# Four low halves of each hybrid layer made on GpSimd instead of VectorE

## The chip, the cores and the metric

The kernel runs on one core of a Trainium2 chip. The metric is the time of one execution on the device, in microseconds, and the number quoted for a kernel is the median of its runs. Five engines work beside each other: TensorE (PE, with its weight loads as PEld), VectorE (DVE), ScalarE (ACT), GpSimd (POOL) and SyncE (SP), which here issues the loads. Each takes its instructions in the order in which the program lists them, and waits between engines are counters (semaphores) that one engine raises and another waits for.

## What is computed

The reference runs two hybrid layers and then a second block on 256 tokens of width 1024. A hybrid layer is a feed-forward part, a mixing part, and a second feed-forward part. Only the mixing part of the two hybrid layers is touched. Cut to what matters:

```python
h = rmsnorm(x, mix_norm) @ w_in                  # 256 x 1024 @ 1024 x 3080
(a_q, a_k, a_v, b_q, b_k, b_v, i_q, i_k, i_w, c_q, c_kv, c_kr) = split_columns(h)
o_a = chunk_relpos_attention(a_q, a_k, a_v, a_rel_bias)               # 6 heads
o_b = dsa_attention(rope(b_q), rope(b_k), b_v, rope(i_q), rope(i_k), i_w)   # 5 heads, top 64 of the index scores
o_c = mla_attention(c_q, c_kv, c_kr, ...)                             # 5 heads
x = x + concatenate([o_a, o_b, o_c]) @ w_out     # 256 x 1024 @ 1024 x 1024
```

All of it is float32, and the products that carry the weights are made in three matmuls on split numbers: a number is its rounded high half plus a low half, and high x high, high x low and low x high are summed.

## The kernel before, in words

**Tiles.** All weights come in tiles, listed in `TILES` in the order of their use. SyncE loads a tile into a slot of RAW. ScalarE writes its rounded copy, the high half, into HIGH (line 276), and VectorE writes its low half, RAW minus HIGH, into LOWS (line 296). `tile_ready` makes TensorE wait until the low half is there. `highs` and `lows` are called at fixed places of ScalarE's and VectorE's programs and work a tile or two ahead: the call at one tile makes the half of the tile behind it (`FAR_HIGH`, `FAR_LOW`). So the low half of the tenth input tile (`in[9]`, 128x2240) is made by the call in front of the ninth, right behind the second block of index scores; those of the four output tiles (`out[0]` to `out[3]`, 128x2048 each) are made at the call for `in[10]` and at the calls `halves` 0, 1 and 2.

**The order of a hybrid layer** is one list, `ORDER`, that TensorE, VectorE and ScalarE each walk through, doing their part of each step. `prod p b` is the product of input tile p for token block b (24 matmuls of 128x280). `dots b` are the index dots of block b, from which VectorE makes the index scores (`index_scores`, lines 1114 to 1132: eight heads, each a TENSOR_SCALAR from a PSUM bank and an addition of two operands in BIG, line 1129). The second `dots` waits for the scores of the first, since it uses the same banks. `heads` are transposes. For each of 16 heads i of attention, `score i` is made on TensorE; VectorE takes the maxima of the rows (line 1205), ScalarE the exponentials (line 1280), and `norm i` on VectorE divides by the sums: two TENSOR_SCALAR on BIG, for token block 0 and 1 (line 1217). `probs i` on TensorE (line 1062) transposes the result and has to wait for `norm i`; `sum i` multiplies by the values, and its low half is made by VectorE in line 1224. `piece m b h` is a part of the output product and reads out[m // 2]. TensorE runs `score i+1` and `sum i-1` ahead of `probs i`, and up to i = 5 there is a product of an input tile or a group of transposes between them as well.

**GpSimd** has its own list for a layer, `hybrid_gpsimd`: it splits the relative biases (`bias_halves`, line 1317 for the subtraction), rotates the index queries and keys, the queries of the third attention, and last the queries and keys of the second attention (`rope`, lines 848 to 852, twice with 128x640, for token block 0 and 1). The last rotation waits for the product of the last input tile, and `heads 10 14` waits for it, by the semaphore `b_roped`.

Of the kernel before, what the change touches and what calls it, by code (L numbers as in the profile page):

```python
# [5 lines left out]
F32 = mybir.dt.float32  # L6
U32 = mybir.dt.uint32
F32R = mybir.dt.float32r
ALU = mybir.AluOpType
# [72 lines left out]
def build(nc, A, out):  # L82
    ctx = ExitStack()
    with ctx:
# [3 lines left out]
        def sig(name):  # L88
            return Signal(ctx.enter_context(nc.semaphore(name)))
# [46 lines left out]
        high_done, low_done = sig("high_done"), sig("low_done")  # L136
# [7 lines left out]
        TILES, tenant = [], [None] * NX  # L144
# [78 lines left out]
        def plan_second():  # L223
            wv = A["w_in_2"][0].rearrange("(k p) n -> p k n", p=128)
            got = {"in": []}
            for x, i in enumerate(ORDER2):
                got["in"].append(plan(wv[:, :, CUTS[i]:CUTS[i + 1]], (8, CUTS[i + 1] - CUTS[i]),
                                      bank_full.at(FILLED2[x]), 1, slots=NS - 1))
            got["out"] = plan_out(A["w_out_2"][0], 0, NS - 1)
            got["wq"] = [plan(query_source(j), (8, 256), query_done.at(j + 3), 1, split=False, slots=NS if j == 0 else NS - 1)  # L230
                         for j in (0, 4, 6)]
            return got

        FFN, HYB = [None] * 4, [None] * 2
# [3 lines left out]
            FFN[2 * l + 1] = plan_ffn(2 * l + 1)  # L238
        SECOND = plan_second()

        FAR_HIGH, FAR_LOW = [], []
# [34 lines left out]
        def lows(e, t):  # L278

            lows_upto(e, FAR_LOW[t.n])  # L280

        def lows_upto(e, n):
            while made["low"] < n:
                u = TILES[made["low"]]
                made["low"] += 1
                if u.split:
                    if u.n == 0:
                        e.wait_ge(first_high.sem, 1)
                        e.tensor_tensor(u.l[:, 0:4, :], u.raw[:, 0:4, :], u.h[:, 0:4, :].bitcast(F32),
                                        ALU.subtract).then_inc(*first_low.up())  # L290
                        e.wait_ge(high_done.sem, u.splits)
                        e.tensor_tensor(u.l[:, 4:8, :], u.raw[:, 4:8, :], u.h[:, 4:8, :].bitcast(F32),
                                        ALU.subtract).then_inc(*low_done.up())
                        continue
                    e.wait_ge(high_done.sem, u.splits)
                    e.tensor_tensor(u.l, u.raw, u.h.bitcast(F32), ALU.subtract).then_inc(*low_done.up())  # L296

        def tile_ready(e, t):

            e.wait_ge(low_done.sem, t.splits)  # L300

        def mm3(e, o, ls, rs, first=0, end=None):

# [343 lines left out]
        def ffn_vector(e, i):  # L647
# [9 lines left out]
            if i == 0:  # L657
                lows_upto(e, 1)
# [118 lines left out]
        iq_done, ik_done = sig("iq_done"), sig("ik_done")  # L777
        qc_done, kv_done, kc_done = sig("qc_done"), sig("kv_done"), sig("kc_done")
        dots_done, scored = sig("dots_done"), sig("scored")
        b_roped, selected, p_step = sig("b_roped"), sig("selected"), sig("p_step")  # L780
        heads_turned, heads_read = sig("heads_turned"), sig("heads_read")
        att_scored, att_shift, att_exp = sig("att_scored"), sig("att_shift"), sig("att_exp")
        att_turned, att_copied = sig("att_turned"), sig("att_copied")
# [56 lines left out]
        def rope(e, x, nh, d, b, off, rt):  # L840
            h = d // 2
            C = ROPE[:, b, off:off + d].unsqueeze(1).broadcast_to([128, nh, d])
            S1 = ROPE[:, b, off + d:off + d + h].unsqueeze(1).broadcast_to([128, nh, h])
            S2 = ROPE[:, b, off + d + h:off + 2 * d].unsqueeze(1).broadcast_to([128, nh, h])
            t1 = rt[0][:, 0:nh * d].rearrange("p (n d) -> p n d", d=d)
            t2 = rt[1][:, 0:nh * d].rearrange("p (n d) -> p n d", d=d)
            e.wait_ge(*p_step.last())
            e.tensor_tensor(t1, x, C, ALU.mult)
            e.tensor_tensor(t2[:, :, 0:h], x[:, :, h:d], S1, ALU.mult)
            e.tensor_tensor(t2[:, :, h:d], x[:, :, 0:h], S2, ALU.mult).then_inc(*p_step.up())  # L850
            e.wait_ge(*p_step.last())
            return e.tensor_tensor(x, t1, t2, ALU.add)
# [86 lines left out]
        def hybrid_tensor(e, l):  # L939
            t = HYB[l]  # L940
            base = NP * l
            turn_tensor(e, X, TURN_IN, updated(X_AFTER[f"hyb{l}"] - 8))
            for what, *a in ORDER:
                if what in ("begin", "prod"):
                    p, b = a
                    w, n = t["in"][p], 2 * p + b
# [35 lines left out]
                elif what == "uq":  # L982
                    w = t["uq"]
# [5 lines left out]
                elif what == "ukv":  # L989
                    w = t["ukv"]  # L990
# [10 lines left out]
                elif what == "dots":  # L1001
                    b = a[0]
# [10 lines left out]
                elif what == "heads":  # L1013
                    if a[0] == 0:
                        e.wait_ge(win_read.sem, 22 * l + 14)
                        e.wait_ge(kv_done.sem, 4 * l + 4)
                    elif a[0] == 4:
                        e.wait_ge(*kc_done.next())
                        e.wait_ge(scored.sem, 2 * l + 2)
                    elif a[0] == 10:  # L1020
                        e.wait_ge(*b_roped.next())
                    for g in range(*a):
                        if HEAD_BANKS[g] in HEAD_BANKS[:g]:
                            before = max(y for y in range(g) if HEAD_BANKS[y] == HEAD_BANKS[g])
# [1 line left out]
                        for x, src in enumerate(HEADS[g][1]):  # L1026
                            m = src.shape[1]
# [46 lines left out]
                elif what == "piece":  # L1074
                    m, b, h = a
                    w, s, q = t["out"][m // 2], slice(b * 128, (b + 1) * 128), slice(h * 512, (h + 1) * 512)
# [24 lines left out]
        def hybrid_vector(e, l):  # L1101
# [55 lines left out]
            for what, *a in ORDER:  # L1157
                if what == "prod":
# [7 lines left out]
                    if a == [3, 1]:  # L1166
# [5 lines left out]
                        x.then_inc(*latent_normed.up())  # L1172
                elif what == "latent_turn":
                    lows_upto(e, t["in"][5].n + 1)
                    e.wait_ge(*latent_turned.next())
                    for k in range(5):
# [122 lines left out]
        def hybrid_gpsimd(e, l):  # L1299
            e.wait_ge(rest_in.sem, 32)  # L1300
            e.wait_ge(bias_in.sem, 16 * (l + 1))
            e.memset(WB[64:128, :, 192:256], NEG).then_inc(*bias_masked.up())

            def bias_halves(views, heads, matrix, src):
                e.wait_ge(*bias_masked.last())
                e.tensor_copy(matrix, src)
                h = heads.start
                for v in views:
                    n = v.shape[1]
                    x = e.tensor_copy(v, WB[:, h:h + n, :])  # L1310
                    h += n
                x.then_inc(*bias_masked.up())
                e.wait_ge(*bias_masked.last())
                h = heads.start
                for v in views:
                    n = v.shape[1]
                    x = e.tensor_tensor(BIAS_LOW[:, h:h + n, :], WB[:, h:h + n, :], v.bitcast(F32), ALU.subtract)
                    h += n
                x.then_inc(*bias_masked.up())

            bias_halves(BIAS_HIGH[0:1], range(0, 3), J_R, J)
            e.wait_ge(win_read.sem, 22 * l + 8)
            for b in range(2):
                rope(e, H[:, b, 2112:2400].rearrange("p (n d) -> p n d", d=32), 9, 32, b, 128, RT).then_inc(*p_step.up())
                rope(e, H[:, b, 3048:3080].rearrange("p (n d) -> p n d", d=32), 1, 32, b, 128, RT).then_inc(*p_step.up())
            e.wait_ge(*p_step.last())
            for b in range(2):
                x = e.tensor_copy(IK[:, b, :, :], H[:, b, 2368:2400].unsqueeze(1).broadcast_to([128, 4, 32]))
            x.then_inc(*index_roped.up())
            e.wait_ge(qc_done.sem, 2 * l + 2)  # L1330
            for b in range(2):
                rope(e, QCV[:, b, :, 64:96], 5, 32, b, 128, RT_LATE).then_inc(*p_step.up())
            e.wait_ge(kv_done.sem, 4 * l + 4)
            for b in range(2):
                e.tensor_copy(KCV[:, b, :, 0:64], KVV[:, b, :, 0:64])
                x = e.tensor_copy(KCV[:, b, :, 64:96], H[:, b, 3048:3080].unsqueeze(1).broadcast_to([128, 5, 32]))
            x.then_inc(*kc_done.up())
            e.wait_ge(index_turned.sem, 2 * l + 2)
            e.wait_ge(latent_split.sem, l + 1)
            bias_halves(BIAS_HIGH[1:3], range(3, 6), IDENT_R, IDENT)  # L1340
            for b in range(2):
                e.wait_ge(win_read.sem, 22 * l + 21 + b)
                x = rope(e, H[:, b, 1152:1792].rearrange("p (n d) -> p n d", d=64), 10, 64, b, 0, RT_LATE)
                x.then_inc(*(b_roped if b else p_step).up())

# [1117 lines left out]
        for g in range(256):  # L2465
            if g in QUERY_AT and QUERY_AT[g][1]:
                u = QUERY_AT[g][0]
# [631 lines left out]
        def tensor(e):  # L3099
            setup_tensor(e)  # L3100
            ffn_tensor(e, 0)
            hybrid_tensor(e, 0)
            ffn_tensor(e, 1)
            ffn_tensor(e, 2)
            hybrid_tensor(e, 1)
            ffn_tensor(e, 3)
            mixer_tensor(e)
            gla_tensor(e)
            mix_out_tensor(e)
            peer_tensor(e)  # L3110
# [27 lines left out]
        def gpsimd(e):  # L3138
            hybrid_gpsimd(e, 0)
            hybrid_gpsimd(e, 1)  # L3140
            peer_gpsimd(e)
# [108 lines left out]
```

## Time and profile before

| | us |
|---|---|
| median of 3 runs | 1996.46 |
| lowest and highest run | 1994.96, 1997.02 |
| span of the profiled execution | 1994.6 |
| PE busy in it | 1838.9 (92%) |
| DVE busy in it | 1405.2 (70%) |
| ACT busy in it | 843.5 (42%) |
| POOL busy in it | 312.1 (16%) |

The profiled execution's span lies 1.9 us below the median of the runs, which includes what lies around the span. Of the span, 200 to 360 us and 740 to 896 us are the mixing parts of the two hybrid layers; the stretches between are feed-forward parts, and from 1150 us on it is the second block, whose last 600 us keep the DMA engines busy. An engine's share of busy time is a mean over these stages; what a change in one stage is worth has to be read from the waits of that stage. Times of single instructions are given from the start of the span.

### The profile page before, as it was taken

How to read it: one execution, taken by the hardware profiler on the slowest of the kernel's cores; microseconds unless marked ns; L12 is line 12 of the kernel's file. 1: busy time of each engine (PE TensorE's matmuls, PEld its weight loads, DVE VectorE, ACT ScalarE, POOL GpSimd, SP SyncE). 2: the span in 40 equal slices, each digit the busy share in tenths (PEclk: the TensorE clock that was granted, in tenths of full speed). 3: DMA queues.
4: the chain of work that ended last, by engine and by line, in shares of the span. 5: the costliest groups of instructions: out<-in, count | busy, mean ns of one | idle time of the engine just before them, and what ended most of it. 6: DMA issues, size and time to landing. Idle time of an engine off the chain costs nothing. (4 is left out here: it accounts for less than half of the span.)

```text
span 1994.6 us, 27138 instructions
## 1 busy us (share of the span) xinstructions
PE 1838.9 (92%) x10742; PEld 1451.3 (73%) x10742; DVE 1405.2 (70%) x2757; ACT 843.5 (42%) x1606; POOL 312.1 (16%) x356
## 2 busy tenths in 40 slices
PE   8999998999999999999999999888999887877776
PEld 8999997999999999878998699775555432322222
DVE  6787677778678775776787577777677476675745
ACT  6233556533353435664333544533543333323323
POOL 0000221000000003200000000013344433433331
PEclk9999999999999999999999999998999999999999
DMA  8665541567566755326674233169999999999997
GB/s 282 198 231 191 182 154 64 191 211 255 178 202 213 250 184 176 129 73 229 215 235 155 64 105 108 49 263 407 414 420 421 421 421 421 422 421 421 421 422 306
DMA packets 216487, 505.03 MB, mean 253 GB/s; under 512 B 8179, under 2 KB 166695, under 8 KB 182696
## 3 DMA queue, kind: packets, MB, share of 16 engines
q1 hardware_dynamic: 179208, 234.84, 35.4%
q0 software_dynamic: 37152, 268.45, 32.4%
q8 instruction: 85, 1.39, 0.3%
q14 instruction: 42, 0.34, 0.0%
HBM read 502.21 MB, written 1.05 MB: 252 GB/s over the span
## 5 line engine op out<-in xcount | busy, mean ns | idle before, releaser
L296 DVE TENSOR_TENSOR LOWS<-RAW,HIGH 128x2048 fp32r<-128x2048 f32 (+4 forms) x146 | 337.1, 2317 | 30.1 <-ACT HIGH L276 29.5
L307 PE MATMUL PB<-HTR,HIGH 128*128 128x256 f32 (+2 forms) x1064 | 307.3, 289 | 1.0 <-DVE LOWS L296 1.0
L276 ACT ACTIVATE HIGH<-RAW 128x2048 fp32r<-128x2048 f32 (+4 forms) x147 | 280.7, 1920 | 59.1 <-DMA RAW<-in_ffn_w_up 30.3
L308 PE MATMUL PB<-HTR,HIGH 128*128 128x256 f32 (+2 forms) x1064 | 305.0, 287 | 0.0
L309 PE MATMUL PB<-HTR,LOWS 128*128 128x256 f32 (+2 forms) x1064 | 304.4, 286 | 0.0
L307 PEld LDWEIGHTS PB<-HTR,HIGH 128*128 128x128 f32 (+1 forms) x1064 | 199.8, 188 | 7.0 <-DVE LOWS L296 1.2
L308 PEld LDWEIGHTS PB<-HTR,HIGH 128*128 128x128 f32 (+1 forms) x1064 | 198.1, 186 | 5.6
L309 PEld LDWEIGHTS PB<-HTR,LOWS 128*128 128x128 f32 (+1 forms) x1064 | 198.2, 186 | 4.2
L764 ACT ACTIVATE BIG<-BIG 128x256 f32<-128x256 f32 x88 | 36.7, 417 | 381.5 <-DVE BIG L689 381.4
L2611 PE MATMUL PB<-RAW,BIG 128*128 128x512 f32 x296 | 145.3, 620 | 45.3 <-ACT BIG L2983 45.3
L2972 ACT ACTIVATE BIG<-BIG 128x2 f32<-128x2 f32 (+1 forms) x130 | 26.3, 203 | 356.6 <-DVE BIG L2875 353.7
L2611 PE MATMUL PB<-HTF,BIG 128*128 128x512 f32 x304 | 142.5, 603 | 32.2 <-ACT BIG L2983 32.2
L307 PE MATMUL PB<-HIGH,HTR 128*128 128x280 f32 (+2 forms) x568 | 166.0, 292 | 1.9 <-DVE LOWS L296 1.9
L3031 POOL DMA_INDIRECT RAW<-in_c_experts,BIG x74 | 70.4, 951 | 612.3 <-PE PB L309 488.5
L308 PE MATMUL PB<-LOWS,HTR 128*128 128x280 f32 (+2 forms) x568 | 163.4, 288 | 0.0
L309 PE MATMUL PB<-HIGH,HTR 128*128 128x280 f32 (+2 forms) x568 | 163.0, 287 | 0.0
L2611 PEld LDWEIGHTS PB<-RAW,BIG 128*128 128x128 f32 x296 | 54.1, 193 | 125.0 <-ACT BIG L2983 66.7
L2611 PE MATMUL PB<-HIF,BIG 128*128 128x512 f32 x292 | 139.8, 602 | 0.0
L2875 DVE CUSTOM_DVE_ANT_0 RAW<-RAW,PB 128x1024 f32<-128x1024 f32 x75 | 91.4, 1219 | 62.7 <-DMA RAW<-in_c_experts,BIG 62.7
L2611 PEld LDWEIGHTS PB<-HTF,BIG 128*128 128x128 f32 x304 | 54.1, 190 | 107.1 <-ACT BIG L2983 56.6
L2875 DVE CUSTOM_DVE_ANT_0 HIF<-HIF,PB 128x1024 f32<-128x1024 f32 x74 | 90.1, 1217 | 59.5 <-DMA HIF<-in_c_experts,BIG 59.5
L2875 DVE CUSTOM_DVE_ANT_0 HTF<-HTF,PB 128x1024 f32<-128x1024 f32 x76 | 92.0, 1218 | 51.1 <-DMA HTF<-in_c_experts,BIG 51.1
(488 smaller groups left out, 4205.3 us busy)
## 6 DMA issues: line engine op xcount, KB each, us to landing
RAW<-in_ffn_w_gate SPq DMA_DIRECT2D x32, 1024.0 KB, 5.4
RAW<-in_ffn_w_up SPq DMA_DIRECT2D x32, 1024.0 KB, 6.0
RAW<-in_ffn_w_down SPq DMA_DIRECT2D x32, 1024.0 KB, 5.2
RAW<-in_w_in SPq DMA_DIRECT2D x23, 1120.0 KB, 5.7
RAW<-in_w_mod SPq DMA_DIRECT2D x20, 1024.0 KB, 5.4
BIG<-in_ffn_w_gate SPq DMA_DIRECT2D x12, 1024.0 KB, 5.7
BIG<-in_ffn_w_up SPq DMA_DIRECT2D x12, 1024.0 KB, 8.3
BIG<-in_ffn_w_down SPq DMA_DIRECT2D x12, 1024.0 KB, 5.0
```

Of the source, the lines that this page charges most:

```text
L276: e.activation(u.h, u.raw, ACT.Copy).then_inc(*high_done.up())
L296: e.tensor_tensor(u.l, u.raw, u.h.bitcast(F32), ALU.subtract).then_inc(*low_done.up())
L307: e.matmul(o, lh, rh, start=k == 0, stop=False)
L308: e.matmul(o, lh, rl, start=False, stop=False)
L309: last = e.matmul(o, ll, rh, start=False, stop=k == len(ls) - 1)
L764: e.activation(F_SG[:, c, :], F_SG[:, c, :], ACT.Silu).then_inc(*silu_done.up())
L2611: x = e.matmul(PB[4 * b + h][:, :], DIAG[:, g % 4, :], PLACES[PLACE_OF[g]][:, 1024 + h * 512:1536 + h * 512], start=g % 128 == 0, stop=g = ...
L2875: e.tensor_tensor_reduce(out=u, in0=u, in1=H2[b], scale=1.0, scalar=0.0, op0=ALU.mult, op1=ALU.add, accum_out=AV[:, b, c:c + 1]).then_inc( ...
L2972: e.activation(AV[:, b, c:c + n], AV[:, b, c:c + n], ACT.Gelu).then_inc(*s_step.up())
L3031: e.indirect_dma_start(out=PLACES[PLACE_OF[g]], out_offset=None, in_=A["c_experts"], in_offset=bass.IndirectOffsetOnAxis(ap=IDX[:, p // 4, ...
```

## The change

In each hybrid layer four low halves leave VectorE's program: those of `in[9]`, `out[1]`, `out[2]` and `out[3]`. GpSimd makes them with the same subtraction: `in[9]` between the second `bias_halves` and the last rotation, the three others behind that rotation. GpSimd waits for the high half of each. TensorE waits for these four by a new semaphore, `pool_done`, which also takes the place of `b_roped`; for all other tiles it counts the low halves that VectorE still makes.

```diff
+        POOL_EARLY = [[HYB[l]["in"][9]] for l in range(2)]
+        POOL_LATE = [HYB[l]["out"][1:4] for l in range(2)]
+        POOL_MIXER = []
+        pool_done = sig("pool_done")
...
+        for t in TILES:
+            t.by_pool = pool_count(t)
+            t.lowered = sum(u.split and not pool_count(u) for u in TILES[:t.n + 1])
...
-                if u.split:
+                if u.split and not u.by_pool:
...
+        def pool_low(e, t):
+
+            e.wait_ge(high_done.sem, t.splits)
+            e.tensor_tensor(t.l, t.raw, t.h.bitcast(F32), ALU.subtract).then_inc(*pool_done.up())
+
         def tile_ready(e, t):
 
-            e.wait_ge(low_done.sem, t.splits)
+            if t.by_pool:
+                e.wait_ge(pool_done.sem, t.by_pool)
+            else:
+                e.wait_ge(low_done.sem, t.lowered)
...
                     elif a[0] == 10:
-                        e.wait_ge(*b_roped.next())
+                        e.wait_ge(pool_done.sem, roped_count(l))
...
             bias_halves(BIAS_HIGH[1:3], range(3, 6), IDENT_R, IDENT)
+            for w in POOL_EARLY[l]:
+                pool_low(e, w)
             for b in range(2):
                 e.wait_ge(win_read.sem, 22 * l + 21 + b)
                 x = rope(e, H[:, b, 1152:1792].rearrange("p (n d) -> p n d", d=64), 10, 64, b, 0, RT_LATE)
-                x.then_inc(*(b_roped if b else p_step).up())
+                x.then_inc(*(pool_done if b else p_step).up())
+            for w in POOL_LATE[l]:
+                pool_low(e, w)
```

What stands in a row on the engines (the line numbers behind the diff are higher by about 32). GpSimd from the end of the second `bias_halves` to the end of the layer, before:

```order
L1317 TENSOR_TENSOR BIGR<-BIG,HTR 128x256
L848 TENSOR_TENSOR BIG<-BIG,CST 128x640 [waits p_step,win_read]
L849 TENSOR_TENSOR BIG<-BIG,CST 128x10x32
L850 TENSOR_TENSOR BIG<-BIG,CST 128x10x32
L852 TENSOR_TENSOR BIG<-BIG 128x640 [waits p_step]
```

and now:

```order
L1349 TENSOR_TENSOR BIGR<-BIG,HTR 128x256
L325 TENSOR_TENSOR LOWS<-RAW,HIGH 128x2240 [waits high_done]
L880 TENSOR_TENSOR BIG<-BIG,CST 128x640 [waits p_step,win_read]
L881 TENSOR_TENSOR BIG<-BIG,CST 128x10x32
L882 TENSOR_TENSOR BIG<-BIG,CST 128x10x32
L884 TENSOR_TENSOR BIG<-BIG 128x640 [waits p_step]
L325 TENSOR_TENSOR LOWS<-RAW,HIGH 128x2048 [waits high_done] x3
```

The rotation of four rows stands there twice, of which one is shown; `in[9]` now stands in front of both, and the three output tiles behind both.

VectorE at the end of the second block of index scores, in front of the maxima of the first two heads, before:

```order
L1132 MEMSET BIG 64x64 [waits v_step]
L296 TENSOR_TENSOR LOWS<-RAW,HIGH 128x2240 [waits high_done]
L1205 TENSOR_REDUCE SM<-PB 128x1 [waits att_scored]
```

and now:

```order
L1164 MEMSET BIG 64x64 [waits v_step]
L1237 TENSOR_REDUCE SM<-PB 128x1 [waits att_scored]
```

The low half of `in[9]` is gone from between the two. VectorE at `norm 7`, behind which `halves 1` stood, before:

```order
L1217 TENSOR_SCALAR BIG<-BIG,SM 128x128 [waits v_step]
L1217 TENSOR_SCALAR BIG<-BIG,SM 128x256
L296 TENSOR_TENSOR LOWS<-RAW,HIGH 128x2048 [waits high_done]
L1224 TENSOR_TENSOR HTR<-PB,HTR 64x256 [waits ot_high]
```

and now:

```order
L1249 TENSOR_SCALAR BIG<-BIG,SM 128x128 [waits v_step]
L1249 TENSOR_SCALAR BIG<-BIG,SM 128x256
L1256 TENSOR_TENSOR HTR<-PB,HTR 64x256 [waits ot_high]
```

The same happened at `halves 0`, ahead of the maxima of head 7, and at `halves 2`.

## Rows read from the trace of the kernel before

**Rows 1.** Busy time by stretch: us, PE, PEld, DVE, ACT, POOL, PEclk, DMA share, GB/s

```profile
262.00:360.00 98.00, 91.58 (x597) 80.78 (x596) 73.84 (x196) 62.32 (x148) 14.50 (x17) 0.98 0.30 101
360.00:740.00 380.00, 379.62 (x2715) 355.88 (x2714) 286.84 (x423) 151.30 (x139) 0.00 (x0) 1.00 0.64 213
798.00:896.00 98.00, 91.58 (x599) 80.78 (x597) 73.17 (x195) 62.03 (x147) 14.22 (x17) 0.98 0.30 99
```

**Rows 2.** Timeline, second index block to in[9]: start, us, engine line operation, [idle before]

```profile
273.52 0.11 DVE L1132 MEMSET BIG<- 64x64 f32 x1
...
273.86 0.73 PE L1010 MATMUL PB<-BIG 32*128 32x128 f32 x16
...
279.21 2.42 DVE L296 TENSOR_TENSOR LOWS<-RAW,HIGH 128x2240 fp32r<-128x2240 f32 x1
...
281.68 0.40 PE L307 MATMUL PB<-HIGH,HTR 128*128 128x280 f32 x1 [0.97 <-DVE LOWS L296]
```

**Rows 3.** Timeline, score 7 to probs 6 on PE and DVE

```profile
308.69 0.92 PE L1048 MATMUL PB<-HTF 98*128 98x128 f32 x4
...
311.64 0.61 DVE L1205 TENSOR_REDUCE SM<-PB 128x1 f32<-128x128 f32 x2
...
312.36 0.55 DVE L1217 TENSOR_SCALAR BIG<-BIG,SM 128x128 f32<-128x128 f32 x2
...
312.96 0.66 PE L1062 MATMUL PB<-CST,BIG 128*128 128x128 f32 x3 [2.70 <-DVE BIG L1217]
```

**Rows 4.** Busy time by stretch around that wait, columns as in Rows 1

```profile
310.00:313.00 3.00, 0.30 (x4) 0.11 (x2) 2.87 (x6) 1.80 (x4) 0.00 (x0) 1.00 0.00 0
313.00:316.50 3.50, 3.50 (x18) 3.50 (x19) 1.70 (x7) 3.06 (x8) 0.00 (x0) 0.54 0.00 0
```

**Rows 5.** Timeline of GpSimd: the subtractions that split the biases

```profile
215.94 1.85 POOL L1317 TENSOR_TENSOR BIGR<-BIG,BIGR 128x768 fp32r<-128x768 f32 x1
...
266.33 1.28 POOL L1317 TENSOR_TENSOR BIGR<-BIG,BIGR 128x512 fp32r<-128x512 f32 x1
267.57 0.74 POOL L1317 TENSOR_TENSOR BIGR<-BIG,HTR 128x256 fp32r<-128x256 f32 x1
```

**Rows 6.** Timeline of DVE: one instruction beside GpSimd's and alone

```profile
217.06 0.75 DVE L411 SCALAR_TENSOR_TENSOR SM<-SM 128x2 f32<-128x2 f32 x1 [5.26 <-ACT BIG L396]
...
362.36 0.16 DVE L411 SCALAR_TENSOR_TENSOR SM<-SM 128x2 f32<-128x2 f32 x1 [0.55 <-ACT BIG L396]
```

**Rows 7.** Timeline of POOL and DVE in the last rotation

```profile
299.06 0.87 POOL L850 TENSOR_TENSOR BIG<-BIG,CST 128x320 f32<-128x320 f32 x1
...
299.11 0.98 DVE L1217 TENSOR_SCALAR BIG<-BIG,SM 128x256 f32<-128x256 f32 x1
...
307.05 1.11 DVE L1217 TENSOR_SCALAR BIG<-BIG,SM 128x128 f32<-128x128 f32 x2
...
307.90 1.67 POOL L852 TENSOR_TENSOR BIG<-BIG 128x640 f32<-128x640 f32 x1
...
308.53 3.19 DVE L296 TENSOR_TENSOR LOWS<-RAW,HIGH 128x2048 fp32r<-128x2048 f32 x1
...
318.37 2.28 DVE L296 TENSOR_TENSOR LOWS<-RAW,HIGH 128x2048 fp32r<-128x2048 f32 x1
```

**Rows 8.** Timeline: first index block's additions, and the high half of in[9]

```profile
263.26 2.11 ACT L276 ACTIVATE HIGH<-RAW 128x2240 fp32r<-128x2240 f32 x1
...
268.32 0.41 DVE L1129 TENSOR_TENSOR BIG<-BIG 128x256 f32<-128x256 f32 x1
```

**Rows 9.** Timeline: high halves of out[2] and out[3], norm 8, probs 8

```profile
309.19 1.90 ACT L276 ACTIVATE HIGH<-RAW 128x2048 fp32r<-128x2048 f32 x1
...
318.64 1.91 ACT L276 ACTIVATE HIGH<-RAW 128x2048 fp32r<-128x2048 f32 x1
...
323.07 0.55 DVE L1217 TENSOR_SCALAR BIG<-BIG,SM 128x128 f32<-128x128 f32 x2
...
324.08 0.49 PE L1062 MATMUL PB<-CST,BIG 128*128 128x128 f32 x3
```

More of the change, by code:

```diff
@@ L239, in build, with roped_count, pool_count @@
         SECOND = plan_second()
+        POOL_EARLY = [[HYB[l]["in"][9]] for l in range(2)]
+        POOL_LATE = [HYB[l]["out"][1:4] for l in range(2)]
+        POOL_MIXER = []
+        pool_done = sig("pool_done")
+        def roped_count(l):
+            return sum(len(POOL_EARLY[m]) + 1 + len(POOL_LATE[m]) for m in range(l)) + len(POOL_EARLY[l]) + 1
+        def pool_count(t):
+            for l in range(2):
+                if t in POOL_EARLY[l]:
+                    return roped_count(l) - len(POOL_EARLY[l]) + POOL_EARLY[l].index(t)
+                if t in POOL_LATE[l]:
+                    return roped_count(l) + 1 + POOL_LATE[l].index(t)
+            if t in POOL_MIXER:
+                return roped_count(1) + len(POOL_LATE[1]) + 1 + POOL_MIXER.index(t)
+            return 0
+        for t in TILES:
+            t.by_pool = pool_count(t)
+            t.lowered = sum(u.split and not pool_count(u) for u in TILES[:t.n + 1])
         FAR_HIGH, FAR_LOW = [], []
@@ L779, in build @@
         dots_done, scored = sig("dots_done"), sig("scored")
-        b_roped, selected, p_step = sig("b_roped"), sig("selected"), sig("p_step")
+        selected, p_step = sig("selected"), sig("p_step")
         heads_turned, heads_read = sig("heads_turned"), sig("heads_read")
```

## The prediction, made before the changed kernel ran

> **What bounds the kernel now.** I read the busy time by stretch first. In the mixing part of the first hybrid layer, 262 to 360 us, TensorE is busy 91.58 of 98.00 us; in the feed-forward parts behind it, 360 to 740 us, 379.62 of 380.00; and the second layer repeats the first, 91.58 of 98.00 [rows 1]. So TensorE is the bound, a stall of it in a mixing part is followed by work that leaves no room to catch up, and what I find in layer 0 counts twice. Next I looked, in the timeline, for the places where TensorE waits for VectorE. There are two that the change touches. Before product 9 it idles 0.97 us for the low half of in[9], which VectorE begins at 279.21, right behind the index scores [rows 2]. Before probs 6 it idles 2.70 us for norm 6 [rows 3], and behind this pause the granted clock is 0.54 over 3.5 us, that is, mostly the lower of its two levels (1.2 instead of 2.4 GHz), which costs (1 - 0.54) x 3.5 = 1.6 us of TensorE's work [rows 4].
>
> **What goes.** VectorE loses 2.42 us at 279.21 [rows 2] and 3.19 and 2.28 us at halves 0 and 1 [rows 7], and as much at halves 2. By this alone, product 9 would start 0.97 us earlier. Behind halves 0 the maxima of head 7, now at 311.64, could be taken as soon as score 7 is ready: its matmuls run from 308.69 for 0.92 us, so at 309.65, which is 2.0 us earlier, and norm 6 with it [rows 3]. A pause of 0.7 instead of 2.7 us would also keep the clock: 2.0 + 1.6 = 3.6 us. All in all 4.6 us per layer. This is the gain that is to be had, if GpSimd's work is free.
>
> **What GpSimd's instructions cost.** It subtracts 128x768 in 1.85 us and 128x512 in 1.28 [rows 5], so 0.57 us for 256 columns, or 2.23 ns a column. Worked out from these: 1.85 + 1472 x 0.00223 = 5.1 us for in[9], and 1.85 + 1280 x 0.00223 = 4.7 us for each output tile. GpSimd's time itself is free: in[9] would be ready at 273.4 and is wanted behind 280, and the last output tile would be ready at about 332 and is wanted by the last pieces, after 350.
>
> **What they do to VectorE.** This decides. While GpSimd runs a tensor_tensor, some instructions of VectorE stand still until it ends. The 128x2 instruction of line 411 takes 0.16 us alone and 0.75 us where it meets the 128x768 subtraction; it starts at 217.06 and ends at 217.81, GpSimd's at 217.79 [rows 5, 6]. The low half at 308.53 takes 3.19 us instead of 2.28: 0.91 more, and GpSimd's instruction that began at 307.90 ends at 309.57, 1.04 us after VectorE's start [rows 7]. The two TENSOR_SCALAR of norm 5 take 1.11 us instead of 0.55; GpSimd is busy with line 850 when they start, and line 852, which waits for line 850's result, starts at 307.90 [rows 3, 7]. In all three the wait lasts to the end of the other instruction, so it is no sharing of a rate. It hits instructions with two operands in SBUF, and TENSOR_SCALAR from SBUF to SBUF, not those with an operand in PSUM. The longest of GpSimd's instructions for which this can be read is 1.85 us; now they are 4.7 and 5.1 us. I carry the reading on to them, because it was the same for 0.87, 1.67 and 1.85 us.
>
> The Trainium skill speaks against this change here: "SBUF — State Buffer", section "Who interferes with whom", says that the two engines share a pair of ports that one of them holds for its whole instruction, however long, while the other is blocked, and that this takes in VectorE's instructions with two SBUF inputs. By the rows up to 1.85 us it holds; that it holds for 5.1 us no run has shown. By that page the sum is the loss below, without it only the gain of 4.6 us per layer.
>
> **The early tile.** Its high half is ready at 263.26 + 2.11 = 265.4 [rows 8] and GpSimd is through with the biases at 267.57 + 0.74 = 268.3 [rows 5], so it starts there. At 268.32 VectorE is at the first addition of the first block of index scores, a two-operand instruction in BIG, with six more behind it [rows 8]. If GpSimd is first, this addition waits until 273.4, 5.1 us; if VectorE is first, the next one waits, from 269.17 until 273.8, 4.6 us. I take 4.85. The scores end, in the old time, at 273.63, and the dots of the second block start at 273.86, right behind [rows 2]: TensorE has no reserve at all and idles 4.85 us. From there to product 9 the order is dots, transposes, product 8, score 0, score 1, which still has to wait for the scores of the second block, so the delay stays; what is regained is the 0.97 us for the low half. A pause of 4.85 us is longer than that of 2.70, so I charge the same 1.6 us of lower clock. Sum: 4.85 - 0.97 + 1.6 = 5.5 us. Bounds: 3.6 (VectorE first, no lower clock) and 5.8.
>
> **The late tiles.** Times are given as before, without the delay that came in above. GpSimd ends its rotation at 309.57 and takes out[1], until 314.3. VectorE comes to norm 6 at 310.4, by the earlier maxima, and its first TENSOR_SCALAR waits for 314.3. The high half of out[2] is ready at 309.19 + 1.90 = 311.1 [rows 9], so GpSimd's next subtraction is waiting at its door and follows at once, until 319.0. Does the second TENSOR_SCALAR come in between? At 299.11 it did not: GpSimd's next instruction began at 299.06 without a wait, and VectorE's second one took 0.98 us [rows 7]. Shortly before 307.90 it did, since GpSimd's line 852 first waited for the result of line 850: both had ended by 307.05 + 1.11 = 308.16, while line 852 ran on to 309.57 [rows 7]. The out[2] case is like the first, since its only wait is long met. So norm 6 ends at 319.3 instead of 312.36 + 0.55 = 312.9 [rows 3]: +6.4 us, and TensorE idles about 9 us instead of 2.70, with the lower clock behind it as before. Then out[3]: its high half ends at 318.64 + 1.91 [rows 9], shifted by the 6.4, at 326.95, and GpSimd works until 331.65. Norm 8, shifted to 329.5, waits 2.2 us; probs 8 had 324.08 - 323.62 = 0.46 in hand [rows 9], which leaves 1.7. Sum: 6.4 + 1.7 = 8.1 us. Bounds: if both TENSOR_SCALAR of norm 6 pass between out[1] and out[2], it ends at 314.9, +2.0, and the sum is 3.7; above, 2 us more if the longer pause costs a longer stretch of lower clock. That halves 2 gets free on VectorE brings nothing: TensorE does not wait for VectorE there.
>
> **Sum.** 5.5 + 8.1 = 13.6 us per layer, 27 for both. The profiled execution goes from 1994.6 to about 2022, and with the 1.9 us that the median of the runs lies above it, the time is **2023.5 us**.
>
> **Rivals.**
> (a) *Both pass at the door*: 5.5 + 3.7 = 9.2 per layer, +18, 2015; without the lower clock behind the early pause 3.9 + 3.7 = 7.6, +15, 2012. For it speaks norm 5 [rows 7], against it 299.11 [rows 7].
> (b) *Faster*: a long subtraction lets VectorE in before its end, say in pieces. The price of a meeting is then below a microsecond, and what stays are the 4.6 us per layer: -9, 1987. It decides by whether the additions of the index scores stand for more than about 1 us. Nothing in the rows shows a release before the end.
> (c) *Nothing*: VectorE is let in part of the way, and the stalls eat the 4.6 us: 1993 to 2000.
> (d) *Only one place*: the early one alone costs 5.5 - 3.6 = 1.9 per layer, +4, 2000; the late one alone (8.1 - 1.0) x 2 = 14, 2011. This needs the two places to behave differently, for which I see no reason but a small shift in time, since the late stall depends on norm 6 coming behind GpSimd.
>
> **How the numbers follow.** The forecast has 0.55; its bounds per layer, 3.6 + 8.1 and 5.8 + 10.1, give 2020 to 2028, and I leave 3 us at either end for what the rows of one execution don't tell, 2017 to 2031; (a) has 0.22 with 2009 to 2017, (d) 0.08, (c) 0.05, (b) 0.10. A difference of 0.2%, 4 us, is about what a measurement of this kernel can tell from no change. Faster is (b), 0.10. Within 4 us are (c) and a part of (d), 0.06. Slower 0.84. The range takes in the forecast, (a) and the late half of (d): 2007 to 2031.
>
> **What would show it.** In the profile after: line 325 on POOL with 5.1 and 4.7 us; an addition of the index scores at about 268.3 that takes some 5 us; TensorE idle for 4 to 5 us before the dots of the second block, and no wait for in[9]; norm 6 with 4 (one blocked) or 9 us (both); TensorE idle as long before probs 6; norm 8 with over 2 us; and the granted clock low behind both pauses. The prediction is wrong if the additions keep their 0.41 us while line 325 runs, or if GpSimd's subtraction comes out far from 2.2 ns a column.

## The result, and the profile after

The changed kernel takes 2019.26 us (median of 4 runs, 2017.90 to 2020.37) against 1995.71 us before: 1.0115 times as long, 95% interval 1.0103 to 1.0128. That is 23.5 us lost; the forecast was 2023.5 us in a range of 2007 to 2031. The span of the profiled execution went from 1994.6 to 2016.9 us; these two executions lie 22.3 us apart, and everything read from the timelines below belongs to them.

The timeline of the changed kernel at the early tile, on GpSimd, VectorE and TensorE (start, us, engine, line, [idle before]), answers to [rows 2, 8]:

```profile
268.39 5.03 POOL L325 TENSOR_TENSOR LOWS<-RAW,HIGH 128x2240 fp32r<-128x2240 f32 x1
...
268.52 5.18 DVE L1161 TENSOR_TENSOR BIG<-BIG 128x256 f32<-128x256 f32 x1
...
274.14 0.42 DVE L1161 TENSOR_TENSOR BIG<-BIG 128x256 f32<-128x256 f32 x1
...
278.65 1.24 PE L1042 MATMUL PB<-BIG 32*128 32x128 f32 x16 [4.53 <-DVE BIG L1164]
...
286.78 0.29 PE L339 MATMUL PB<-HIGH,HTR 128*128 128x280 f32 x1
```

The addition that took 0.41 us before takes 5.18. It ends at 273.70, 0.28 us behind GpSimd's instruction, which ends at 273.42. TensorE, which had no pause before the dots of the second block, has one of 4.53 us. Product 9 starts with no wait for the low half of in[9], but at 286.78 instead of 281.68.

At the late tiles, answering to [rows 3, 7, 9]:

```profile
314.16 8.96 POOL L325 TENSOR_TENSOR LOWS<-RAW,HIGH 128x2048 fp32r<-128x2048 f32 x2
...
315.01 8.25 DVE L1249 TENSOR_SCALAR BIG<-BIG,SM 128x128 f32<-128x128 f32 x2
...
323.32 0.90 PE L1094 MATMUL PB<-CST,BIG 128*128 128x128 f32 x3 [8.42 <-DVE BIG L1249]
...
330.70 4.57 POOL L325 TENSOR_TENSOR LOWS<-RAW,HIGH 128x2048 fp32r<-128x2048 f32 x1 [7.58 <-ACT HIGH L300]
...
333.14 2.47 DVE L1249 TENSOR_SCALAR BIG<-BIG,SM 128x128 f32<-128x128 f32 x2
...
335.67 0.55 PE L1094 MATMUL PB<-CST,BIG 128*128 128x128 f32 x3 [1.33 <-DVE BIG L1249]
```

The two TENSOR_SCALAR of norm 6 take 8.25 us instead of 0.55. They end at 323.26, 0.14 us behind the second of GpSimd's subtractions (314.16 + 8.96 = 323.12). Asked for in narrow windows, the pair comes apart:

```profile
315.01 3.74 DVE L1249 TENSOR_SCALAR BIG<-BIG,SM 128x128 f32<-128x128 f32 x1
...
318.67 4.60 DVE L1249 TENSOR_SCALAR BIG<-BIG,SM 128x256 f32<-128x256 f32 x1
```

The first ends at 318.75, just behind out[1]; the second is held for the whole of out[2]. Those of norm 8 take 2.47 us and end with the third subtraction. TensorE's pause before probs 6 is 8.42 us instead of 2.70.

The busy time by stretch (us, PE, PEld, DVE, ACT, POOL, PEclk, DMA share, GB/s) shows the granted clock behind the early pause (first row), in the late pause (second) and behind it (third):

```profile
278.00:282.00 4.00, 3.35 (x27) 3.12 (x28) 2.46 (x9) 0.87 (x2) 0.00 (x0) 0.57 0.00 0
315.00:323.00 8.00, 0.00 (x0) 0.00 (x0) 7.99 (x2) 1.90 (x6) 8.00 (x2) 0.77 0.00 0
323.00:327.00 4.00, 3.68 (x19) 3.65 (x20) 1.96 (x8) 2.37 (x5) 0.12 (x1) 0.60 0.00 0
```

### The profile page after: what moved, and what is told of

Read it like the earlier page. It is cut to its first block and busy times, and to the rows that moved or that the text cites. A ratio compares the mean times of both kernels' runs of the same rounds, so it can differ in the third digit from the quotient of the medians.

```text
span 2016.9 us, 27138 instructions
## 1 busy us (share of the span) xinstructions
PE 1836.9 (91%) x10742; PEld 1451.6 (72%) x10742; DVE 1414.4 (70%) x2749; ACT 842.5 (42%) x1606; POOL 349.1 (17%) x364
## 5 line engine op out<-in xcount | busy, mean ns | idle before, releaser
L320 DVE TENSOR_TENSOR LOWS<-RAW,HIGH 128x2048 fp32r<-128x2048 f32 (+2 forms) x138 | 316.7, 2304 | 29.9 <-ACT HIGH L300 29.3
```

## The experiments

All times are medians, beside the kernel before on the same chip. The ratio, with its 95% interval in brackets, is taken over all runs and is not the quotient of the two medians; the two differ by up to 0.1%, so small gains are given by both where it matters. The diffs are against the changed kernel and show the lines that count; a run of "the late tiles alone" or "the early tile alone" also empties the other list.

**The two parts apart.** First only the early tile:

```diff
-        POOL_LATE = [HYB[l]["out"][1:4] for l in range(2)]
+        POOL_LATE = [[] for l in range(2)]
```

> Only the low half of in[9] is made on GpSimd; out[1] to out[3] stay on VectorE. Theory (GpSimd's subtraction holds the port that VectorE's two-operand additions need, until it ends): the first addition of the first index block takes about 5.2 us in each layer, TensorE idles about 4.5 us before the dots of the second block, norm 6 is as before; 4.5 to 5 us per layer, in all +9 to +10 us, about 2005 us. Rival (the early tile is harmless, all of the loss comes from the late ones): no addition over 0.5 us, in[9] ready earlier, -2 us, about 1994.

Measured: 2003.14 us against 1996.02, ratio 1.0035 (1.0021 to 1.0049). TensorE's pause before the dots is 4.51 us. It came about a little differently: the first addition waited for the split of the biases (0.87 us), and it was the second that waited for in[9] (4.73 us). Norm 6 keeps its 0.55 us and TensorE its pause of 2.70 before probs 6. But the granted clock behind this pause is full, in both layers, where it was 0.54 and 0.51 before:

```profile
318.21:321.71 3.50, 3.17 (x23) 2.87 (x23) 2.61 (x12) 3.45 (x10) 0.00 (x0) 1.00 0.00 0
857.48:860.98 3.50, 3.17 (x23) 2.87 (x23) 2.61 (x12) 3.45 (x10) 0.00 (x0) 1.00 0.00 0
```

In the first layer TensorE is 5.25 us late ahead of this pause (314.70 instead of 309.45) and only 3.81 late at probs 8 (327.89 instead of 324.08). So the early stall brought the lower clock behind its own pause, and the kernel no longer had it behind the next. In the full change it had both. Then only the late ones:

```diff
-        POOL_EARLY = [[HYB[l]["in"][9]] for l in range(2)]
+        POOL_EARLY = [[] for l in range(2)]
```

> Only out[1] to out[3] are made on GpSimd; in[9] stays on VectorE. Theory: the additions of the index scores keep 0.41 us, the two TENSOR_SCALAR of norm 6 take over 8 us together and those of norm 8 over 2, and the loss is what the changed kernel showed for this part, 6 to 7 us per layer, +12 to +14 us in all, about 2008 to 2010 us. Together with the early tile alone it should add up to the 23.5 us of the full change. Rival (the late stall is a consequence of the shift by the early one): norm 6 under 2 us, about 1990 us.

Measured: 2009.84 us against 1996.02, ratio 1.0068 (1.0051 to 1.0085). VectorE's timeline there:

```profile
310.52 8.26 DVE L1249 TENSOR_SCALAR BIG<-BIG,SM 128x128 f32<-128x128 f32 x2
```

So the late stall needs no shift by the early one. By medians the parts cost 7.1 and 13.8 us, together 20.9 of 23.5; by ratios 1.03% of 1.15%, which agrees within the intervals. The early part came out 2 us below what was expected of it; what came back behind norm 6, 1.4 us in the first layer and 1.2 in the second, is of the size of both gaps, but no run separates it.

**The meeting without the move.** Is it the meeting of the two instructions that costs, or the moved work? In the next two kernels VectorE makes every low half itself, as before, and GpSimd has one more instruction at the early place, whose result nobody reads. VectorE's low half of in[9] waits for it, which keeps the order safe.

```diff
-            e.tensor_tensor(t.l, t.raw, t.h.bitcast(F32), ALU.subtract).then_inc(*pool_done.up())
+            raw, high, low, a, c = MEM[t.slot]
+            e.tensor_tensor(FREE[0:96, 6:14, :], shaped(raw[0:96, a:a + 2048], (8, 256)),
+                            shaped(high[0:96, c:c + 2048], (8, 256)).bitcast(F32), ALU.subtract).then_inc(*pool_done.up())
```

> VectorE makes every low half as before. GpSimd in addition makes a subtraction of the same tile in[9] (96 x 2048, two operands in SBUF) at the place of the early tile, into memory that nobody reads, and VectorE's low half of in[9] waits for its end. No work is moved, so all that changes is the meeting. Theory (reading port held): the first addition that it meets takes 4 to 5 us, TensorE idles 4 us or more before the dots, 4 to 5 us per layer, about 2004 to 2006 us. Rival (the loss is from the moved tile, its semaphore or the changed order): within 1 us of before, 1996.

Measured: 2004.55 us against 1996.02, ratio 1.0041 (1.0028 to 1.0053). The six runs spread widely, from 1999.60 (the one of the timeline below) to 2008.22, but the fastest is still slower than the slowest of the 16 of the kernel before, 1999.37. The other kernel has a memset in that place:

```diff
+            e.memset(FREE[0:96, 6:14, :], 0.0).then_inc(*pool_done.up())
```

> As the kernel with the added subtraction, but GpSimd's added instruction is a memset of the same 96 x 2048, which writes SBUF and reads nothing there. Theory (what is held is the path by which the second operand is read): VectorE's additions keep 0.41 us beside it and the time is that of before, 1996 within 1 us. Rival (GpSimd holds VectorE up by any access to SBUF, or by being busy): an addition is lengthened by what is left of the memset, 1 to 4 us, and the time rises by up to 8 us.

Measured: 1996.69 us against 1996.02, ratio 1.0002 (0.9993 to 1.0012). The timelines, first with the subtraction:

```profile
268.05 4.60 POOL L328 TENSOR_TENSOR HTF<-RAW,HIGH 96x2048 f32<-96x2048 f32 x1
...
268.58 4.35 DVE L1162 TENSOR_TENSOR BIG<-BIG 128x256 f32<-128x256 f32 x1
...
277.88 0.89 PE L1043 MATMUL PB<-BIG 32*128 32x128 f32 x16 [3.70 <-DVE BIG L1165]
```

and with the memset:

```profile
269.74 1.82 POOL L327 MEMSET HTF<- 96x2048 f32 x1
...
269.79 0.42 DVE L1160 TENSOR_TENSOR BIG<-BIG 128x256 f32<-128x256 f32 x1
...
270.64 0.41 DVE L1160 TENSOR_TENSOR BIG<-BIG 128x256 f32<-128x256 f32 x1
```

With the same work on VectorE as before, a subtraction on GpSimd alone brings the loss back, and two additions lie wholly inside the memset and take 0.42 and 0.41 us. It is thus neither the moved work nor a busy GpSimd that costs. The two added instructions differ in that one reads SBUF and the other does not, but also in their operation and in length. That it is the reading is borne out by an instruction with one operand and no arithmetic, in the kernel before. A copy on GpSimd that meets VectorE's subtraction, which ends at 263.86, takes 0.70 us; the same copy behind it takes 0.45, and the copy of the second layer that meets nothing 0.46:

```profile
261.37 2.49 DVE L296 TENSOR_TENSOR LOWS<-RAW,HIGH 128x2240 fp32r<-128x2240 f32 x1 [5.34 <-ACT HIGH L276]
...
263.47 0.70 POOL L1335 COPY BIG<-BIG 128x320 f32<-128x320 f32 x1 [3.97 <-ACT BIG L1265]
...
264.39 0.45 POOL L1335 COPY BIG<-BIG 128x320 f32<-128x320 f32 x1
```

This is what the Trainium skill says in "SBUF — State Buffer", section "Who interferes with whom": a VectorE instruction with two SBUF inputs is in the way of a GpSimd instruction that reads SBUF, not of one that only writes it. Both halves of that agree with these runs: 4.35 us for the addition beside the subtraction, 0.42 and 0.41 beside the memset.

**One size: how long a single instruction is.** The subtraction is cut into equal pieces at the same place, by the same total of columns. First the late tiles alone, in 8 pieces each:

```diff
+            n = int(np.prod(t.shape)) // 8
+            for x in range(8):
+                y = e.tensor_tensor(low[:, a + x * n:a + (x + 1) * n], raw[:, a + x * n:a + (x + 1) * n],
+                                    high[:, c + x * n:c + (x + 1) * n].bitcast(F32), ALU.subtract)
+            y.then_inc(*pool_done.up())
```

> As the kernel with only the late tiles on GpSimd, but each of the three subtractions is cut into 8 of 128x256 (0.70 us each by the split of the biases), otherwise in the same place. Theory (the port is held for one instruction, and VectorE gets in behind each): the two TENSOR_SCALAR of norm 6 take under 2 us together instead of 8.3, those of norm 7 or 8 under 2, TensorE's pause before probs 6 falls below 2.7 us, and the time is 1990 to 1998 us instead of 2010. Rival (GpSimd keeps VectorE out for a whole run of instructions that follow each other without a wait): norm 6 still takes 8 us or more and the time stays near 2010.

Measured: 1992.29 us against 1995.89, ratio 0.9984 (0.9975 to 0.9994). What cost 13.8 us as three instructions of 128x2048 now gains 3.6 (3.2 by the ratio). The pieces and norm 6, 7 and 8:

```profile
310.23 16.78 POOL L328 TENSOR_TENSOR LOWS<-RAW,HIGH 128x256 fp32r<-128x256 f32 x24
...
311.07 1.40 DVE L1254 TENSOR_SCALAR BIG<-BIG,SM 128x128 f32<-128x128 f32 x2
...
317.47 1.25 DVE L1254 TENSOR_SCALAR BIG<-BIG,SM 128x128 f32<-128x128 f32 x2
...
322.63 1.04 DVE L1254 TENSOR_SCALAR BIG<-BIG,SM 128x128 f32<-128x128 f32 x2
```

GpSimd works without a pause for 16.78 us, and VectorE still gets in behind a piece each time. TensorE's pause before probs 6 is 1.56 us. Then the early tile alone, in 8 pieces and in 4:

> As the kernel with only the early tile on GpSimd, but its subtraction is cut into 8 of 128x280 (about 0.75 us each). Theory (port held for one instruction): the additions of the first index block take their turns with the pieces, each 0.3 to 0.8 us longer than 0.41, together 2 to 3 us instead of 4.8; the dots start 2 to 3 us late and 0.97 us are regained, so +1 to +2 us per layer, 1998 to 2000 us. Rival (kept out for the whole run of pieces): the first addition takes 5 us and more, 2003 us and above.

Measured: 1993.63 us against 1995.89, ratio 0.9990 (0.9981 to 0.9999): a small gain where a small loss was expected, with an interval that barely leaves out no change. The additions and the pieces:

```profile
268.12 7.31 POOL L328 TENSOR_TENSOR LOWS<-RAW,HIGH 128x280 fp32r<-128x280 f32 x8
...
268.70 0.50 DVE L1166 TENSOR_TENSOR BIG<-BIG 128x256 f32<-128x256 f32 x1
...
269.63 0.50 DVE L1166 TENSOR_TENSOR BIG<-BIG 128x256 f32<-128x256 f32 x1
```

> Only in[9] on GpSimd, at the early place, in 4 pieces of 128x560 (1.3 us each) instead of 8 or 1. Theory (a piece holds the port to its end; an addition arrives about 0.45 us after the one before, so it waits for a piece of 0.7 us hardly at all, and for one of 1.3 us some 0.8 us): four additions of about 1.2 us, the dots 3 us late, 0.97 of them regained, 2 us and more lost per layer, 1999 to 2003 us. Rival (any cutting is enough, or the loss comes from the first piece only): 1994 to 1996 us, as with 8 pieces.

Measured: 2000.66 us against 1996.18, ratio 1.0023 (1.0014 to 1.0033), and

```profile
267.35 6.01 POOL L328 TENSOR_TENSOR LOWS<-RAW,HIGH 128x560 fp32r<-128x560 f32 x4
...
267.91 1.12 DVE L1166 TENSOR_TENSOR BIG<-BIG 128x256 f32<-128x256 f32 x1
...
269.46 1.10 DVE L1166 TENSOR_TENSOR BIG<-BIG 128x256 f32<-128x256 f32 x1
...
276.05 0.73 PE L1047 MATMUL PB<-BIG 32*128 32x128 f32 x16 [2.53 <-DVE BIG L1169]
```

The same columns cost 7.1 us in one piece, 4.5 in four, and gain 2.3 in eight. The reason can be read off the starts. VectorE's additions start 0.93 us apart with 8 pieces, since between two of them stands a TENSOR_SCALAR from PSUM that meets nobody. A piece of 0.8 us runs under it and is nearly over when the next addition comes, which costs 0.09 us (0.50 instead of 0.41); GpSimd is the one that waits, 7.31 us for its eight. Only the last addition, which has no TENSOR_SCALAR in front of it, takes 0.89. A piece of 1.4 us is not over, and each of the four additions that meet one waits 0.7 us. With 8 pieces the dots come 0.8 us later, but the wait for the low half before product 9 (0.97 us) is gone: at probs 8 this kernel has gained 0.9 us in the first layer and 0.8 in the second. In the expectation for 8 pieces I had put 0.3 to 0.8 us in front of each addition and forgotten the part that runs under the TENSOR_SCALAR.

**The place instead of the length.** GpSimd's subtraction of out[1] alone, behind norm 6, once in 8 pieces and once whole:

```diff
-        POOL_EARLY = [[HYB[l]["in"][9]] for l in range(2)]
-        POOL_LATE = [HYB[l]["out"][1:4] for l in range(2)]
+        POOL_EARLY = [[] for l in range(2)]
+        POOL_LATE = [HYB[l]["out"][1:2] for l in range(2)]
...
             for w in POOL_LATE[l]:
+                e.wait_ge(att_normed.sem, NP * l + 7)
                 pool_low(e, w)
```

> Only out[1] is made on GpSimd, in 8 pieces, and only after norm 6 (a wait on its semaphore); in[9], out[2] and out[3] stay on VectorE. Theory: norm 6 meets nothing and comes 2 us earlier, since VectorE has no low half in front of the maxima of head 7; the pause before probs 6 is 0.7 us, the granted clock stays full behind it; norm 7 meets pieces and loses up to 1.4 us, part of which TensorE feels. 2 to 3.6 us per layer are gained, 1989 to 1992 us. Rival (the gain of a free VectorE doesn't reach TensorE, since ScalarE or the next norm ends last): 1995 to 1997 us.

Measured: 1992.21 us against 1995.89, ratio 0.9976 (0.9967 to 0.9985).

> As the one before, but out[1] is one subtraction of 4.6 us behind norm 6. Theory: norm 7 comes 3.6 to 5 us behind norm 6, so it waits at most 1 us for the end of the subtraction; 2 to 3.6 us per layer gained, 1989 to 1993 us: where the instruction stands decides, not its length. Rival (any long subtraction on GpSimd in the attention part costs some microseconds wherever it stands): slower than before, 1998 us or more.

Measured: 1989.60 us against 1995.89, ratio 0.9975 (0.9965 to 0.9985). The medians lie 2.6 us apart and the ratios 0.01%, so no difference between the two could be told. With the whole instruction, the timeline and the stretches of [rows 3, 4] read:

```profile
310.28 0.55 DVE L1249 TENSOR_SCALAR BIG<-BIG,SM 128x128 f32<-128x128 f32 x2
...
310.89 0.55 PE L1094 MATMUL PB<-CST,BIG 128*128 128x128 f32 x3 [0.71 <-DVE BIG L1249]
...
310.91 4.53 POOL L325 TENSOR_TENSOR LOWS<-RAW,HIGH 128x2048 fp32r<-128x2048 f32 x1 [1.43 <-DVE BIG L1249]
...
314.73 1.06 DVE L1249 TENSOR_SCALAR BIG<-BIG,SM 128x128 f32<-128x128 f32 x2
```

```profile
310.00:313.00 3.00, 2.29 (x20) 2.12 (x19) 1.53 (x7) 2.95 (x8) 2.09 (x1) 1.00 0.00 0
313.00:316.50 3.50, 2.41 (x12) 1.93 (x12) 3.43 (x11) 3.50 (x10) 2.44 (x1) 1.00 0.00 0
```

The pause before probs 6 is 0.71 us instead of 2.70, as the prediction had worked out for a free GpSimd, and the granted clock stays at 1.00 behind it, where it was 0.54. Norm 7 meets the last 0.7 us of the subtraction and takes 0.5 us more. TensorE is 3.7 us ahead at line 1071 behind probs 6 (313.24 instead of 316.98), near the prediction's 3.6 for this place. Then a new wait of 1.09 us, for ScalarE's copies of the transposed heads, stands before the first piece of the output product, and 2.8 us are left at probs 8 (321.23 instead of 324.08); the second layer adds 2.5. The rest of what this execution gained, 1.5 us, arose behind the mixing parts, where the clock stays full behind the pause that ends at 905.31 and fell in the kernel before behind the one that ends at 910.66:

```profile
905.31 0.47 PE L621 MATMUL PB<-HIGH,BIGR 128*128 128x512 f32 x1 [2.56 <-DVE BIGR L729]
...
905.30:909.30 4.00, 3.99 (x22) 3.47 (x23) 3.45 (x5) 1.57 (x2) 0.00 (x0) 1.00 1.09 349
```

**Both gains together**, the early tile in 8 pieces and out[1] whole behind norm 6:

```diff
             for w in POOL_EARLY[l]:
-                pool_low(e, w)
+                pool_low(e, w, 8)
...
             for w in POOL_LATE[l]:
-                pool_low(e, w)
+                e.wait_ge(att_normed.sem, NP * l + 7)
+                pool_low(e, w, 1)
```

> The two parts that gained, together: in[9] on GpSimd in 8 pieces at the early place, and out[1] on GpSimd as one subtraction behind norm 6; out[2] and out[3] on VectorE. Theory: the gains are at two places of TensorE's program and add up, about 0.10% and 0.25%, 1988 to 1990 us. Rival (TensorE, freed at one place, waits at the next): no better than the second alone, 1991 us.

Measured: 1987.24 us against 1996.18, ratio 0.9965 (0.9951 to 0.9978). 0.10% and 0.25% add up to the 0.35% measured. Against the kernel before it is clearly faster. Against out[1] alone it is not by time alone, since the intervals overlap (0.9951 to 0.9978 and 0.9965 to 0.9985). The timeline has both gains: no wait before product 9, a pause of 0.72 us before probs 6, and 3.3 us gained in the first layer's mixing part, where out[1] alone gained 2.8. The idea of the change pays, and its form lost it.

## Why the prediction was right, and where its sizes were off

**What bounds, and that nothing catches up**: right. Layer 0 ends its late part 11.6 us behind (probs 8 at 335.67 instead of 324.08), and the feed-forward parts give nothing back. Layer 1 adds 12.6 (884.65 instead of 860.51). That is 1 us more than the first, against "counts twice"; the granted clock behind its two pauses is lower, 0.50 over the 4 us from 826.22 and 0.51 over the 4 us from 871.79, against 0.57 and 0.60.

**GpSimd's price**: 5.03 us for in[9], 4.49 to 4.57 for the output tiles, against 5.1 and 4.7. The straight line through the short subtractions was a little steep; in the late part this is 0.4 us over two instructions. The Trainium skill, "GPSIMD Engine Reference", section "Elementwise — side-by-side cycle accounting", gives 4497 ns for a tensor_tensor addition of 2048 float32 columns. These rows, of subtractions, agree with it; the line missed it by 0.2 us.

**The early tile**: right in kind and nearly in size. It was held that an addition would wait for the whole subtraction; it took 5.18 us instead of 0.41, that is 4.77, against 4.85. The dots began 4.79 us late, of which 0.20 stood before the stage began, so 4.6. The lower clock cost 1.4 us, against 1.6: the delay grew from 4.79 us at 278.65 to 6.24 at 281.85 (275.61 before). Product 9 won back 1.1 us, against 0.97, and line 1071 behind it, at 291.34 instead of 286.63, another 0.4, of which the prediction had nothing. What stays is 4.5 us against 5.5.

**The late tiles**: that VectorE's second TENSOR_SCALAR would be shut out again by out[2] was the choice on which the most hung, 4.4 us per layer, and it was right: 8.25 us for the pair. Without the 4.65 us of the early delay, norm 6 ended at 318.6, forecast 319.3: 5.7 us late against 6.4. Norm 8 waited 1.9 us (2.2 forecast) and cost TensorE 1.5 (1.7). Between the two, 0.3 us came back: line 1071 behind probs 6 is at 327.05 instead of 316.98, 10.07 us late, where probs 6 was 10.36. The part's sum is 11.59 - 4.65 = 6.9 us against 8.1; the terms mis-sized are GpSimd's two instructions (0.4), their start and VectorE's end behind them (0.3), norm 8 (0.2), and the 0.3 that came back, which were not in the sum. The prediction charges the lower clock behind the early pause on top of the one behind norm 6. The full change had both. With the early pause alone the second was gone (1.00 in both layers), and no row that the prediction reads could tell which it would be: here the 1.6 us had luck.

**The whole**: 27 us forecast, 23.5 measured, 22.3 in the two profiled executions. Besides the terms above, 1.7 us came back outside the mixing parts. Behind them TensorE is 24.1 us late (934.78 instead of 910.66) and at 1286.71, instead of 1264.32, only 22.4. Before, the granted clock fell behind the pause that ends at 910.66, and after it did not, behind nearly the same pause. First the kernel before, then after:

```profile
910.66 0.77 PE L589 MATMUL PB<-HIGH,BIGR 128*128 128x512 f32 x1 [2.53 <-DVE BIGR L697]
...
911.00:915.00 4.00, 4.00 (x12) 3.14 (x12) 3.19 (x5) 1.92 (x2) 0.00 (x0) 0.62 1.09 348
```

```profile
934.78 0.47 PE L621 MATMUL PB<-HIGH,BIGR 128*128 128x512 f32 x1 [2.45 <-DVE BIGR L729]
...
935.00:940.00 5.00, 5.00 (x33) 4.48 (x33) 3.86 (x6) 2.80 (x3) 0.00 (x0) 1.00 1.09 359
```

(1 - 0.62) x 4 = 1.5 us fits the 1.7, and the delay falls just there: from 24.12 us at 910.66 to 22.58 at 914.13, where the changed kernel is at 936.71. Why the clock stays full here, no run shows.

**The rivals.** (a), both instructions pass between out[1] and out[2], fell at once. (b), VectorE is let in before the end, fell for one instruction of any length up to 5.03 us. Its gain of 4.6 us per layer seems near what the last kernel got, 8.9 us or 4.5 per layer by medians (7.0 us by the ratio), but not for its reasons: in that kernel's timeline 3.3 and 3.2 us arise in the mixing parts, 1.5 from the clock behind 904.62, and the rest in the second block. (c) fell with (b). (d), only one of the places, fell with the first two experiments. The prediction did not see that pieces of the same work in the same place would turn the loss into a gain, since it priced one length only.

## What to carry to other kernels

Work moved from VectorE to GpSimd is not free because GpSimd idles: price each of its instructions that reads SBUF as a lock that lasts to its end, and look in the timeline for VectorE's instructions with two operands in SBUF, or TENSOR_SCALAR from SBUF to SBUF, that will come while it lasts and for who waits for them. If one of them is on the path, cut the moved work into pieces that last no longer than it takes VectorE to come from one such instruction to the next (0.85 us here: pieces of 0.8 us cost 0.09 us per addition, pieces of 1.4 us cost 0.7), or start it by a semaphore behind the last of them. Count what a pause of TensorE does to its clock on both sides of the sum, and don't take for granted that the same pause does the same in the other kernel.

## What the runs showed of the hardware that was not expected

- Cutting is worth far more than in proportion: additions beside pieces of 128x280 took 0.50 us, beside pieces of 128x560 1.1 us, beside one of 128x2240 5.18 us, and alone 0.41.
- Not every instruction of VectorE that reads SBUF is held up. In the changed kernel, while line 325 ran on GpSimd, a RECIPROCAL took 0.15 us (314.82), the two MAX8 0.60 (331.25) and the MATCH_REPLACE8 with 256 columns 0.40 (332.10), as they do alone.
- Between two of GpSimd's instructions that follow each other at once, one waiting instruction of VectorE gets in, and not two: the pair of norm 6 was held by out[1] and then by out[2], 3.74 and 4.60 us, while beside the 24 pieces the pairs of norm 6, 7 and 8 were held 0.5 to 0.9 us.
- An instruction of GpSimd that only writes (a memset of 1.82 us) held up neither of the two additions that fell inside it.
- It goes both ways: a copy of GpSimd from SBUF took 0.70 us instead of 0.45 where VectorE's subtraction was running when it came.
- The length of a pause of TensorE does not tell the clock behind it. The pause before probs 6, 2.70 us, was followed by the lower clock in the kernel before (0.54) and not with the early tile alone (1.00). Behind the mixing parts it was the lower clock after 2.53 us (0.62, before) and 2.49 us (0.57, out[1] in 8 pieces), and full after 2.45 us (the change) and 2.56 us (out[1] whole). With the late tiles in pieces, one execution has a pause of 1.56 us before probs 6 in both layers, with TensorE busy for 1.96 and 2.00 of the 3.50 us up to it: the clock behind it was 0.52 in the first layer and 1.00 in the second.
